# Gating output tiles instead of output weights, and modulating x in place beside its load, in a two-layer decoder trunk

## What was changed

The transfers of x no longer wait for `ada_w`. Transposed x is first copied raw into `hT`; when shift and scale are there, ScalarE and VectorE modulate `hT` in place, each half of the blocks. The output weights are loaded as bf16 and not multiplied; the gate is multiplied into each output tile by an added VectorE operation ahead of the residual, in both layers. All 16 late pieces of the modulation are computed in the tail. The loads of the convolution's result back into SBUF are issued by ScalarE instead of SyncE.

```diff
@@ sp_program
         for tt in range(NT):
-            if tt in (4, 8):
-                e.wait_ge(ada_in[tt // 4 - 1], 64)
             e.dma_start(out=xs[:, tt, :], in_=x_c[rem(tt)]).then_inc(xy_moved[tt], 16)
...
-            if co >= 0 and j == 3:
-                for k in range(4):
-                    e.wait_ge(c_out[k], 16 * (co + 1))
-                e.dma_start(out=cTb[:, co, :]..., in_=c_d[co]...).then_inc(sem["c_moved"], 16)
-            if n == 14:
-                e.wait_ge(sem["later_mm"], 4)
-                for kc in range(2):
-                    e.dma_start(out=stg0[kc], in_=wo0_d[...]).then_inc(wo0_in[kc], 16)
...
-        for kc in range(2, 8):
-            (waits on wog_dve, wog_pool)
-            e.dma_start(out=stg0[kc % 4], in_=wo0_d[...]).then_inc(wo0_in[kc % 4], 16)
@@ pe_program
-        modulation()
-        transposes(0, 0, xn0[0])
+        for tg in range(4):
+            transposes(0, tg, xn0[tg % 2])
+            if tg % 2 == 1:
+                modulation(tg // 2)
...
             if cc == 0:
-                e.wait_ge(sem["hT_dve"], 8 * r + 8)
+                e.wait_ge(sem["hT_act"], 4 * r + 4)
+                e.wait_ge(sem["hT_dve"], 4 * r + 4)
...
-            if n in LATER_AT:
-                later(LATER_AT[n], 4 + (n - CONV_LAG + 1) % 2)
...
-            if 4 <= n - LATER_Z + 4 < len(LATER):       # LATER_Z = 7
-                later(n - LATER_Z + 4, 6 + (n - LATER_Z) % 2)
+            if 0 <= n - LATER_Z < len(LATER):           # LATER_Z = 2
+                later(n - LATER_Z, 6 + n % 2)
@@ act_program
+        def hT_scale(tg):
+            for c in range(0, 8, 2):
+                dst = hT[:, c, tg * 512:(tg + 1) * 512]
+                e.activation(out=dst, in_=dst, func=AF.Identity,
+                             scale=modA[:, 0, c:c + 1], bias=modT[:, 0, c:c + 1]).then_inc(sem["hT_act"], 1)
+        def rows_back(cc):
+            for j in range(4):
+                e.wait_ge(c_out[j], 16 * (cc + 1))
+            e.dma_start(out=cTb[:, cc, :]..., in_=c_d[cc]...).then_inc(sem["c_moved"], 16)
@@ dve_program
         def hT_evict(tg):
             for c in range(8):
-                e.tensor_scalar(out=hT[...], in0=bankb[4 + c % 4][:, 0:512], scalar1=modA[...], scalar2=modT[...],
-                                op0=ALU.mult, op1=ALU.add).then_inc(sem["hT_dve"], 1)
+                e.tensor_copy(out=hT[...], in_=bankb[4 + c % 4][:, 0:512]).then_inc(sem["hT_raw"], 1)
+        def hT_scale(tg):
+            for c in range(1, 8, 2):
+                e.tensor_scalar(out=dst, in0=dst, scalar1=modA[:, 0, c:c + 1], scalar2=modT[:, 0, c:c + 1],
+                                op0=ALU.mult, op1=ALU.add).then_inc(sem["hT_dve"], 1)
...
-        for kc in (0, 2):
-            e.wait_ge(wo0_in[kc], 16)
-            e.tensor_tensor(out=wog0[:, kc, :], in0=stg0[kc], in1=gate_rep[:, 0, :], op=ALU.mult)
...
+        def gated_out(n):
+            e.wait_ge(sem["out_mm"], n + 1)
+            e.tensor_tensor(out=og0[:, :], in0=banks[4 + n % 2][:, :],
+                            in1=gate_rep[:, 0, half * 512:(half + 1) * 512], op=ALU.mult).then_inc(sem["og"], 1)
         def residual(n):
-            e.wait_ge(sem["out_mm"], n + 1)
-            e.tensor_tensor(out=xs[...], in0=banks[4 + n % 2][:, :], in1=xs[...], op=ALU.add)
+            e.wait_ge(sem["og"], n + 1)
+            e.tensor_tensor(out=xs[...], in0=og0[:, :], in1=xs[...], op=ALU.add)
         for n in range(TAIL):
+            m = n - OUT_LAG
             if n < 32:
                 normalised(n)
+            if 0 <= m < 32:
+                gated_out(m)
+            if n < 32:
+                normalised_sum(n)
+            if 0 <= m < 32:
+                residual(m)
             if 1 <= n < 33:
                 gate_product(n - 1)
-            if 0 <= n - OUT_LAG < 32:
-                residual(n - OUT_LAG)
@@ pool_program
         e.wait_ge(sem["conv_mm"], 32)
-        e.wait_ge(sem["gate"], 4)
-        for kc in (1, 3, 4, 5, 6, 7):
-            e.tensor_tensor(out=wog0[:, kc, :], in0=stg0[kc % 4], in1=gate_rep[:, 0, :], op=ALU.mult)
+        for kc in range(8):
+            if kc == 4:
+                load_later(2)
+                load_later(3)
+            e.dma_start(out=wo0s[:, kc, :], in_=wo0_d[kc * 128:(kc + 1) * 128, :]).then_inc(sem["wo0_in"], 16)
...
         for kc in range(8):
             e.wait_ge(sem["item_mm"], 7 * NI + WT_LAST[kc] + 1)
-            e.tensor_tensor(out=wog1[kc], in0=stg1[kc % 2], in1=gate_rep[:, 1, :], op=ALU.mult)
+            e.dma_start(out=wo1s[kc], in_=wo1_d[kc * 128:(kc + 1) * 128, :]).then_inc(sem["wo1_in"], 16)
```

More of the change, by code:

```diff
@@ L28 @@
     "mod_mm", "modT", "modA", "later_mm", "gate",
-    "ss", "std", "rstd_x", "xn_pool", "xn_dve", "hT_tr", "hT_act", "hT_dve",
+    "ss", "std", "rstd_x", "xn_pool", "xn_dve", "hT_tr", "hT_raw", "hT_act", "hT_dve",
     "ag_mm", "sig", "u", "taps_pool", "taps_dve", "conv_mm", "c", "c_moved", "csq", "s1_mm", "s2_mm", "s1", "s2",
     "mu", "mu2", "var", "lnvar", "rstd_c", "nmr",
-    "z0_mm", "sz0", "cn", "cnm", "sn", "uz", "wog_pool", "wog_dve", "out_mm", "x_add",
+    "z0_mm", "sz0", "cn", "cnm", "sn", "uz", "wo0_in", "out_mm", "og", "x_add",
     "v_ones", "item_mm", "sq", "nrm_mm", "ln_q", "rstd_q", "qk", "vt", "turn_mm", "v",
-    "sz1", "s_mm", "pexp", "pmask", "pv_mm", "ln_den", "rden", "onum", "uT",
+    "sz1", "s_mm", "pexp", "pmask", "pv_mm", "ln_den", "rden", "onum", "uT", "wo1_in",
     "end_l0",
@@ L91 @@
 LATER = [(0, 2, j) for j in range(4)] + [(1, part, j) for part in range(3) for j in range(4)]
-LATER_AT = {2 * k + 6: k for k in range(4)}
-LATER_Z = 7
+LATER_Z = 2
 GATES_BEFORE = [0]
@@ L165, in build @@
     w0z_in = [nc.alloc_semaphore(f"w0z_in{i}") for i in range(8)]
-    wo0_in = [nc.alloc_semaphore(f"wo0_in{i}") for i in range(4)]
-    wo1_in = [nc.alloc_semaphore(f"wo1_in{i}") for i in range(2)]
     u_moved = [nc.alloc_semaphore(f"u_moved{i}") for i in range(4)]
@@ L256, in build @@
     ar.reset(mark0)
-    stg0_all = ar.alloc([2, D], F32)
-    stg0 = [ar.t[:, top // 4:top // 4 + D], ar.t[:, top // 4 + D:top // 4 + 2 * D], stg0_all[:, 0, :], stg0_all[:, 1, :]]
-    xn1 = stg0_all.bitcast(BF16).rearrange("p a (b c) -> p (a b) c", c=D)
+    xn1 = ar.alloc([4, D], BF16)
     sqx = ar.alloc([D], BF16)
@@ L262, in build @@
     S2 = ar.alloc([S], F32)
-    t1 = [ar.alloc([512], F32) for _ in range(2)]
+    t1 = ar.alloc([512], F32)
+    og0 = ar.alloc([512], F32)
     t2 = [ar.alloc([512], F32) for _ in range(2)]
@@ L266, in build @@
     szt = [ar.alloc([512], BF16) for _ in range(4)]
-    wog0 = ar.alloc([8, D], BF16)
+    wo0s = ar.alloc([8, D], BF16)
     ar.reset()
@@ L287, in build @@
     VT = ar.alloc([S], BF16)
-    wog1 = [w1sl[i].rearrange("p a b -> p (a b)") for i in (0, 1, 2, 3, 4, 5, 6, 7)]
-    stg1 = [q0[0].bitcast(F32), k0.bitcast(F32)]
+    wo1s = [w1sl[i].rearrange("p a b -> p (a b)") for i in (0, 1, 2, 3, 4, 5, 6, 7)]
+    og1 = [ot, rd]
     def sp_program(e):
@@ L355, in sp_program @@
                 e.dma_start(out=uT_d[hp][:, r * 512:(r + 1) * 512], in_=uT[:, r * 512:(r + 1) * 512]).then_inc(uT_out[r], 16)
[L357 to L361, removed]
         e.wait_ge(sem["item_mm"], 8 * NI)
@@ L389, in columns, with modulation @@
             return mm
[L391 to L399, removed]
+        def modulation(part):
+            e.wait_ge(ada_in[part], 64)
+            if part == 0:
+                e.wait_ge(sem["sc2h"], 1)
+            take(part, "modT", part + 1)
+            for j in range(4):
+                mm = columns(adaslot[part][j], part, 4 * j)
+            mm.then_inc(sem["mod_mm"], 1)
         def later(k, b):
@@ L427, in transposes @@
                 pb = 4 + c % 4 if l == 0 else 6 + c % 2
-                take(pb, ("hT_dve", "hT_act")[l], 8 * tg + c + 1)
+                take(pb, ("hT_raw", "hT_act")[l], (0, 16)[l] + 8 * tg + c + 1)
                 for j in range(4):
@@ L495, in out_tile0 @@
             if n == 0:
-                e.wait_ge(sem["wog_pool"], 6)
-                e.wait_ge(sem["wog_dve"], 2)
+                e.wait_ge(sem["wo0_in"], 128)
             pb = 4 + n % 2
-            take(pb, "x_add", n + 1)
+            take(pb, "og", n + 1)
             for kc in range(8):
                 mm = e.matmul(banks[pb][:, :], lhsT=cTb[:, kc, tt * 128:(tt + 1) * 128],
-                              rhs=wog0[:, kc, (n % 2) * 512:(n % 2 + 1) * 512], start=(kc == 0), stop=(kc == 7))
+                              rhs=wo0s[:, kc, (n % 2) * 512:(n % 2 + 1) * 512], start=(kc == 0), stop=(kc == 7))
             mm.then_inc(sem["out_mm"], 1)
@@ L510, in pe_program @@
                 ag_tile(n)
-                if n < 3:
-                    transposes(0, n + 1, xn0[(n + 1) % 2])
             elif n < 36:
@@ L553, in project @@
             if hp == 0 and it < 12:
-                e.wait_ge(sem["hT_act"], 8 * (r + 1))
+                e.wait_ge(sem["hT_act"], 16 + 8 * (r + 1))
             b = it % 4
```

(130 more changed lines are left out.)

22 lines of the change are left out of this document (removed).

## The computation

```python
D_MODEL, BATCH, SEQ, DEPTH = 1024, 8, 2048, 2

def ada_modulation(c, w, b):
    mod = jax.nn.silu(c) @ w + b
    shift, scale, gate = jnp.split(mod, 3, axis=-1)
    return shift[:, None, :], scale[:, None, :], gate[:, None, :]

def conformer_conv_mixer(h, w_in, conv_w, conv_b, ln_g, ln_b, w_out):
    val, glu_gate, z = jnp.split(h @ w_in, 3, axis=-1)
    u = val * jax.nn.sigmoid(glu_gate)
    u = causal_depthwise_conv31(u, conv_w) + conv_b      # lax.conv_general_dilated
    u = jax.nn.silu(layer_norm(u, ln_g, ln_b))
    return (u * jax.nn.silu(z)) @ w_out

def reference(...):
    for layer in range(DEPTH):
        shift, scale, gate = ada_modulation(c, ada_w[layer], ada_b[layer])
        h = rms_norm(x, norm_g[layer]) * (1.0 + scale) + shift
        # layer 0: the convolution mixer above
        # layer 1: QK-norm, three groups of dilated windows, 16 heads, SiLU gate, @ w_out
        y = mixer(h)
        x = x + gate * y
    return x
```

## The kernel as it stood

| | |
|---|---|
| three runs | 1362.4, 1368.28 and 1458.71 us; median 1368.28 us |
| profiled execution | 1366.09 us; span of its slowest core 1364.4 us, of all cores 1346.2 to 1364.4 us |
| busy share of the span | PE 84%, ACT 60%, DVE 57%, POOL 14% |
| 0 to 35 us | PE busy 1.85 us, DMA share 0.94 |
| 35 to 80 us | PE busy 25.29 us, DMA share 0.85 |
| 280 to 290 us (after the convolution) | PE busy 0.00 us, DMA share 0.96, granted clock 0.52 |
| 290 to 300 us | PE busy 0.00 us, DVE 9.66 us in 5 instructions, POOL 8.21 us in 3 |
| 330 to 340 us (the tail) | PE busy 9.91 us, DVE 6.93 us, granted clock 1.00 |
| 400 to 450 us (end of the tail) | PE busy 32.42 us, ACT 40.48 us, DVE 23.36 us |
| 500 to 1270 us (attention) | PE busy 717.73 us |
| 1270 to 1364 us | PE busy 77.77 us, DVE 41.49 us |

### Its profile

One profiled execution on the slowest core, in us unless ns is written; L12 is line 12 of the kernel. 1 busy time (PEld: TensorE's weight loads), 2 busy tenths in 40 slices (PEclk: granted clock), 3 DMA queues, 4 the chain that ended last, 5 costly groups with the idle time before them and its releaser, 6 DMA issues.

```text
span 1364.4 us, 27215 instructions; the slowest of 8 cores (1346.2 to 1364.4 us)
## 1 busy us (share of the span) xinstructions
PE 1149.9 (84%) x8866; PEld 674.5 (49%) x9024; DVE 776.0 (57%) x1272; ACT 823.4 (60%) x1340; POOL 184.6 (14%) x190
## 2 busy tenths in 40 slices
PE   0578779728987699999998999999999999998788
PEld 0335445404443246556556556556556556556444
DVE  1345546456764245665665666656656756757633
ACT  2331122304488667877877877877877877787500
POOL 2232323240311200000000000000000000004100
PEclk9989899968998799999999999999999999999789
DMA  9946766564700310220220220220221221203323
GB/s 177 251 99 134 154 146 140 123 185 81 120 1 0 59 30 11 48 51 10 47 52 10 47 51 13 44 51 16 42 51 17 40 51 17 40 9 109 124 93 154
DMA packets 73445, 98.97 MB, mean 73 GB/s; under 512 B 38336, under 2 KB 47328, under 8 KB 73312
## 3 DMA queue, kind: packets, MB, share of 16 engines
q0 software_dynamic: 19728, 44.67, 20.1%
q1 hardware_dynamic: 53584, 52.57, 13.1%
HBM read 121.42 MB, written 20.46 MB: 104 GB/s over the span
## 4 chain that ended last, share of the span: by engine, by line
PE 62%; DMA 12%; ACT 11%; issue 9%; DVE 4%; SPq 1%; POOL 1%; ACTq 0%; DVEq 0%; POOLq 0%
PE bank L574 27%; DMA conv_in<-arena 7%; PE bank L561 6%; PE bank L602 5%; PE bank L651 4%; PE bank L541 4%; PE bank L625 4%; DMA arena<-ada_w 4%; PE bank L449 3%; PE bank L487 3%; PE bank L501 2%; PE bank L620 2%; ACT arena L758 2%; ACT arena L768 2%; ACT hT L685 1%
## 5 line engine op out<-in xcount | busy, mean ns | idle before, releaser
L574 PE MATMUL bank<-hT,arena 128*128 128x512 bf16 x1946 | 486.9, 382 | 5.5 <-ACT hT L685 0.8
L574 PEld LDWEIGHTS bank<-hT,arena 128*128 128x128 bf16 x2048 | 200.6, 100 | 184.5 <-issue 4.3
L789 ACT ACTIVATE arena<-bank 128x512 bf16<-128x512 f32 (+1 forms) x320 | 179.6, 561 | 31.0 <-PE bank L602 30.7
L758 ACT ACTIVATE arena<-bank,epsb 128x512 f32<-128x512 f32 x192 | 131.9, 687 | 109.8 <-PE bank L541 105.0
L1038 DVE SCALAR_TENSOR_TENSOR arena<-bank,gq,arena 128x512 bf16<-128x512 f32 x96 | 84.8, 883 | 159.9 <-ACT arena L761 159.9
L561 PE MATMUL bank<-arena,hT 128*128 128x128 bf16 x2048 | 135.2, 219 | 6.1 <-issue 5.5
L602 PE MATMUL bank<-arena 128*128 128x256 bf16 (+1 forms) x768 | 119.4, 251 | 22.2 <-ACT arena L789 22.0
L761 ACT ACTIVATE arena<-arena 128x512 f32<-128x512 f32 x192 | 121.1, 631 | 18.1 <-ACT arena L758 0.7
L449 PE MATMUL bank<-hT,arena 128*128 128x512 bf16 x503 | 123.4, 401 | 7.2 <-DVE hT L884 6.2
L561 PEld LDWEIGHTS bank<-arena,hT 128*128 128x128 bf16 x2048 | 125.2, 106 | 8.0
L768 ACT ACTIVATE arena<-bank 128x512 bf16<-128x512 f32 x192 | 112.8, 588 | 22.0 <-PE bank L574 20.6
(11 more groups left out here) (98 smaller groups left out, 1418.0 us busy)
## 6 DMA issues: line engine op xcount, KB each, us to landing
arena<-w POOLq DMA_DIRECT2D x80, 256.0 KB, 4.5
arena<-ada_w POOLq DMA_DIRECT2D x24, 512.0 KB, 6.4
xs<-x SPq DMA_DIRECT2D x16, 512.0 KB, 13.3
arena<-wo SPq DMA_DIRECT2D x16, 512.0 KB, 4.3
y<-xs SPq DMA_DIRECT2D x16, 512.0 KB, 2.6
arena<-w POOLq DMA_DIRECT2D x8, 512.0 KB, 6.5
conv_in<-arena SPq DMA_DIRECT2D x32, 128.0 KB, 4.5
arena<-conv_in SPq DMA_DIRECT2D x32, 128.0 KB, 2.7
```

The costliest lines, as they stand in the source:

```text
L574: mm = e.matmul(banks[b][:, :], lhsT=w[:, dc, :], rhs=hT[:, dc, r * 512:(r + 1) * 512], start=(dc == 0), stop=(dc == 7))
L758: e.activation(out=sdt[n % 2][:, :], in_=banks[4][:, :], func=AF.Ln, scale=1.0 / 64, bias=epsb[:, 0:1]).then_inc(sem["ln_q"], 1)
L789: e.activation(out=dst, in_=banks[5][:, 0:tot], func=AF.Exp).then_inc(sem["pexp"], 1)
```

## Forecast, written ahead of the run

The prediction saw waits for transfers and transposes as the cost in three stretches, with attention untouched, and VectorE level with TensorE at 3.6 us per tail step. 1366 - 3 - 7 - 9 - 1 = 1346 us, range 1328 to 1363.

## Measured

The edit cost 7.9% of the run time.

The changed kernel takes 1474.87 us (median of 4 runs, 1469.68 to 1578.72), the kernel before 1367.64 us in the same comparison. The ratio is 1.0785, 95% interval 1.0732 to 1.0839: slower by 7.8%. Forecast were 1346 us and a range of 1328 to 1363. The highest runs of both kernels (1578.72 and 1458.71 us) are disturbed ones that the ratio leaves out.

What follows compares the result with a forecast made beforehand.

Steps and rivals of the forecast that it cites:

- its term for the tail: Tail after the convolution: 0.69 us more VectorE work in each of 32 steps makes its second half slip about 5 us.
- the price the prediction named for VectorE pacing all 32 steps: Tail, in the counter-case: VectorE paces it with 0.7 us more in all 32 steps, 22 us against 14 gained.
- the busy sum that the prediction made: Tail step: VectorE's 0.71 + 0.79 + 0.70 + 0.69 + 0.69 = 3.6 us, as much as TensorE's 1.87 + 1.73.
- The forecast gains of 3 and 7 us: Start: first four tiles back to back, gain 3 us; convolution: ada_w gate wait and SyncE's store wait go, gain 7.
- The normalisation and the first output tile: After the convolution: normalisation some 8 us earlier, first output tile at about 312 instead of 326.99; net 9 after the slip.
- A gain of 1 us: End: GpSimd's multiplications vanish, while the added operation lengthens the last residual by 0.8 us; gain 1 us.
- The strongest counter-case (1378 us): Start and tail: first tile at 80 us, 12 us lost, and VectorE pacing all 32 steps; slower by over 2% 0.04.

## Review

### Why the prediction was wrong

- **Main cause: the order of VectorE's instructions in the tail.** The step of the prediction that failed is its term for the tail. It added the new operation's 0.69 us to VectorE's sum per step, found it equal to TensorE's 3.6 us, and gave it 5 us in all. It read the change as work and not as a place in a queue. The change put the gate multiplication, which waits for the output tile of this step, ahead of the normalised sum and the gate product. The SiLU of z (the projection whose tiles TensorE computes in the tail, the z tiles) needs the buffer that the gate product frees, and the next z tile needs the PSUM bank that the SiLU frees; in TensorE's order the next output tile stands behind that z tile. So z tile, output tile, four VectorE operations and the SiLU run one after another: 9.55 us a step instead of 4.2. With gate and residual moved behind the gate product, and nothing else changed, the kernel took 1387.28 us instead of 1474.87, 87.6 us less. The kernel before, with nothing changed but its residual moved to the early place, went from 1368 to 1437.96 us. The loop accounts for the stretch up to the last z tile, 75.0 of the 87.6 us by the medians of the eight cores; what the order costs behind it, 10.6 us, was not taken apart.
- **The half clock is a multiplier, not the cause.** During these waits TensorE idles 3.5 us a step, the granted clock falls to 0.67 on average (338 to 380 us), and z tiles take up to 3.57 instead of 1.89 us, which lengthens the loop once more. Where a z tile of the changed kernel did run in 1.89 us, the step was 7.9 to 8.0 us long, so an estimated 1.6 of the 9.55 us are the clock's. With only the normalised sum brought ahead of the gate operation, VectorE's part of the loop fell by 0.4 us and the step by 1.7 us, and the kernel took 1443.38 us. The Trainium skill says in "TensorE: Matmul & The Clock Gate", Part 1, that the throttled state is the default and activity releases it; the trace agrees: 0.67 granted where TensorE keeps pausing, 1.00 in the same window of the kernel before.
- **The price of the operation was mis-sized as well.** 5 us were forecast for the slip of the tail. With gate and residual behind the gate product, the kernel took 1387.28 us with the multiplication and 1367.86 without it (which leaves the gate of layer 0 out of the computation): 19.4 us. That is near 32 x 0.69 = 22 us, the price the prediction named for VectorE pacing all 32 steps, but only a part of it has this reason. By the medians of the eight cores 6.65 us lie up to the last z tile, where VectorE was not full (22.47 of 30 us busy) and the operation lies on a loop that spans two steps: 9.0 to 9.5 us for two steps with it, 3.9 to 4.3 us a step, TensorE's own work, without it. Another 8.55 us lie behind the last z tile, where VectorE ran without a pause for some steps, 3.46 us each with five operations against 2.7 us with four. So the busy sum that the prediction made does hold in a part of the tail, after the z tiles have left TensorE's list.
- **The start and the convolution.** The first tile was expected at 65 to 73 us and came at 83.7. The mechanism was right, the size was not: the last of x landed at 68.84 us, and the square, root, scaling, transposes, modulation and pass over `hT` behind it took 15 us in a row. Most of the delay was made up: the last value/GLU tile came 1 us later than before on the slowest core and 4.5 us later by the medians of the eight cores. The first four tiles now take 19 us in a row (83.7 to 102.4 us) and the gate parts are gone from this stage, as the prediction had it; how much each gave back was not measured by a run. The forecast gains of 3 and 7 us are not to be seen: the convolution ended 9.3 us later on the slowest core and 4.2 by the medians, and on the slowest core TensorE's waits for the round trip of u grew from 13.3 to 20.1 us.
- **The normalisation and the first output tile.** They were expected 8 and 14 us sooner, since the waits for w_out and GpSimd's multiplications go. Both went, and yet the first normalised tile came at 286.8 us instead of 286.3 (medians), now behind the last store of the convolution's result (5.25 us) and the reload of its statistics (7.01 us), and the first output tile 6.5 us later (11 on the slowest core). Eight pieces of late modulation instead of three stand ahead of this tile on TensorE, with transfers of `ada_w` behind w_out in the queue, one of 11.06 us. The prediction counted those pieces as work where TensorE idles and not as waits for transfers. It did not decide the time: from the kernel of 1387.28 us, starting the pieces three steps later brought the tile 6 us sooner on the slowest cores, and the kernel took 1389.64 us.
- **The end.** A gain of 1 us was forecast for the last stage. From the last projection to the end it is 92.5 us before and 92.3 after on the slowest cores, and 92.6 and 94.3 by the medians: no gain.
- **The other side.** The strongest counter-case (1378 us) named a late start and VectorE pacing the tail. The size of the second came nearly true, 19 instead of 22 us, but VectorE's pace is its reason in a part of the tail only; the loop of 88 us was in neither case, so that 4 in 100 for slower was too little for a change that reorders an in-order queue.
- **The balance.** 1474.87 = 1367.6 before + 87.6 for the place + 19.4 for the operation, and 0.3 for everything else. That 0.3 is a sum of parts that cancel, not a sign that they did nothing. In the run without layer 0's gate multiplication, by the medians of the eight cores, the first output tile comes 5.7 us later than in the kernel before, layer 1's projections take 3.5 us less, and the last stage takes 1.2 us more. These terms were not taken apart by runs.

### What to carry to other kernels

When an operation is put into an in-order queue, ask what stands behind it and who waits for that, and follow the waits round until they come back: an operation that waits for this step's result must stand behind everything that the next step needs. Count each such loop, with the steps that it spans, against the busiest engine's time for as many steps; an operation that fits in the engine's busy sum is still paid for if the loop has less slack than its length. Make the busy sum for each stretch of a loop by itself, too: it can be far from full in one part of the tail and full in the next. A page in which every engine is less busy and one wait comes in many pieces of like length, once a step, is the mark of such a loop.

### What the runs showed of the hardware that was not expected

- The granted clock closes a feedback on a loop with pauses: a step made 0.4 us shorter in VectorE's part (TensorE's pause in it fell from 3.5 to 3.1 us) became 1.7 us shorter in all, as 0.81 of the clock was granted instead of 0.67. From 340 to 460 us it was 0.88 to 0.93 on the eight cores instead of 0.75 to 0.79.
- Layer 1, which the prediction took to be untouched, became a little shorter. From its first to its last projection the eight cores took 808.1 to 813.3 us before and 806.7 to 808.2 after the change (medians 809.8 and 807.7); 806.3 to 807.5 with gate and residual moved behind the gate product; 805.8 to 807.2 without layer 0's gate multiplication; and 808.9 to 813.7 in the variant of the kernel before with the early residual, which keeps GpSimd's multiplications of the weights. In the kernel before these run from 1243.6 to 1268.8 us on the slowest core, and a VectorE mask there took up to 2.56 us, where 0.41 us is the median earlier. The Trainium skill says in "Trainium Architecture — The Big Picture", "What this means for kernel authors", that VectorE and GpSimd contend for a shared port pair, which is locked and not shared out; the long VectorE operations agree with it, though no run took these multiplications away alone.
